# A twelve-slot state ring and the first mLSTM head prepared between the last projection steps

## What was changed

The ring has twelve slots, of which six are loaded early. The two new early slots lie in the memory of `x`, so `x` is stored to device memory (1.18 MB) ahead of the early loads and is loaded back when those slots' last states are stored. Head 0's queries, keys, values, gate rows and scores, and its first old-state products and outer products, come between the steps 26 to 31 of the projection; the spread gate rows of head 0 move to the other half of `bc`. The block diagonals are built in another order, and the queries wait for two of their signals, the keys for all five. Each ring slot's loads share a semaphore with earlier cache loads where there is one.

```diff
-C_SLOTS = 10
-C_EARLY = 4
+C_SLOTS = 12
+C_EARLY = 6
...
+USES_0 = USES[:5] + ["bc0", "bc1", "kt0", "kt1", "ks", "vt0", "vt1", "vs"] + USES[13:]
...
+        assert x_at == spare_at + 4 * slot and C_EARLY * slot <= 4 * slot + 4 * MT * T
...
+            sp.wait_ge(xin_ready, 3 * MT)
+            sp.wait_ge(sq_ready, 8 * 4 + 8)
+            sp.dma_start(kept_x, x.rearrange("p m t -> p (m t)")).then_inc(stored, 16)
+            for i in range(4):
+                c_load(i)
+            sp.wait_ge(stored, 32)
-            for i in range(C_EARLY):
+            for i in range(4, C_EARLY):
                 c_load(i)
             weight_rounds(STEP0[IN_C] // W_SLOTS + 1, STEP0[OUT_C] // W_SLOTS)
...
-            sp.wait_ge(c_out[6], 16 * len(range(6, NH * ITEMS, C_SLOTS)))
+            sp.wait_ge(c_out[8], 16 * len(range(8, NH * ITEMS, C_SLOTS)))
             weights_back(7)
+            for s in (4, 5):
+                sp.wait_ge(c_out[s], 16 * len(range(s, NH * ITEMS, C_SLOTS)))
+            sp.dma_start(x.rearrange("p m t -> p (m t)"), kept_x).then_inc(x_in[1], 16)
...  ScalarE, in the projection's loop
-                if g == G_PARTS + 6:
-                    gate_exps()
-                if g == G_PARTS + 7:
-                    qk(0)
-                if g == G_PARTS + 8:
-                    keys_by_token(0)
+                if g == UM * UNITS[IN_C] - 4:
+                    qk(0)
+                    gate_exps()
+                if g == UM * UNITS[IN_C] - 3:
+                    gate_taken()
+                    head_rows(0)
+                    keys_by_token(0)
+                    act.wait_ge(step_done, base + 29)
+                    own_keys(0)
+                if g == UM * UNITS[IN_C] - 2:
+                    exps(0)
+                    act.wait_ge(step_done, base + 30)
+                    values_by_token(0)
+            act.wait_ge(step_done, base + 31)
+            own_values(0, 0)
             act.wait_ge(out_taken, OUT0[OUT_C])
...  ScalarE, behind the heads
-            for i in (4, 5):
+            for i in (6, 7):
                 act.wait_ge(c_out[i], 16 * len(range(i, NH * ITEMS, C_SLOTS)))
...  VectorE, in the projection's loop
+                if g == UM * UNITS[IN_C] - 3:
+                    queries(0)
+                    arguments(0)
+                    dve.wait_ge(gcol_taken, 1)
+                    keys_low(0)
+                if g == UM * UNITS[IN_C] - 2:
+                    values_low(0)
+                    weights(0)
+                if g == UM * UNITS[IN_C] - 1:
+                    new_state(0, 0, 0)
+                    new_state(0, HALF_B, 0)
...  GpSimd
-                for i, which in enumerate((3, 1, 2, 0)):
+                for i, which in ((0, 3), (3, 0), (1, 1), (2, 2)):
...  TensorE
-                pe.wait_ge(bd_ready, 5 * h + 5)
+                pe.wait_ge(bd_ready, 5 * h + 2)          # qk
...
+                pe.wait_ge(bd_ready, 5 * h + 5)          # keys_by_token
...  TensorE, in the projection's loop
-                if g == G_PARTS + 7:
-                    qk(0)
-                if g == G_PARTS + 8:
-                    gate_columns()
-                    keys_by_token(0)
+                if g == UM * UNITS[IN_C] - 5:
+                    qk(0)
+                if g == UM * UNITS[IN_C] - 4:
+                    gate_columns()
+                    head_rows(0)
+                    keys_by_token(0)
+                if g == UM * UNITS[IN_C] - 3:
+                    values_by_token(0)
+                    scores(0)
+                if g == UM * UNITS[IN_C] - 2:
+                    pe.wait_ge(gcol_taken, 1)
+                    pe.wait_ge(out_taken, OUT0[IN_C] + g + 1)
+                    old_state(0, 0)
+                    outers(0, 0)
+            pe.wait_ge(out_taken, OUT0[OUT_C])
-            pe.wait_ge(gcol_taken, 1)
-            values_by_token(0)
-            head_rows(0)
-            scores(0)
```

More of the change, by code:

```diff
@@ L122 @@
         "bc0", "bc1", "sc", "nu0", "nu1", "n", "mean"]
+USES_0 = USES[:5] + ["bc0", "bc1", "kt0", "kt1", "ks", "vt0", "vt1", "vs"] + USES[13:]
+assert sorted(USES_0) == sorted(USES)
 VT_BANKS = (6, 7, 2, 3, 6, 7)
@@ L182, in program @@
         w_parts_end = o
+        x_at = o
         x, o = at("x", o, MT, T)
@@ L304, in program @@
         ew, o = at("ew", tail, 3 * P + NS)
+        vtk_s0, _ = at("vtk_s0", o, DH, parts=NS)
         hs_f, o = at("hs_f", o, CT, NS)
@@ L337, in program, with sample_vtk @@
         ps = ctx.enter_context(nc.psum_tensor("ps", [P, 8, 512], F32))
+        def sample_vtk(h):
+            return vtk_s if h else vtk_s0
         def qz_of1(h, e, b):
@@ L468, in program @@
         qs_ready = sem("qs_ready")
-        c_in = [sem(f"c_in{s}") for s in range(C_SLOTS)]
+        tile_in = kv_in + [sem(f"c_in{s}") for s in range(len(kv_in), C_SLOTS)]
         c_out = [sem(f"c_out{s}") for s in range(C_SLOTS)]
@@ L494, in program @@
         y1_ready = sem("y1_ready")
+        kept_x = nc.dram_tensor("kept_x", (P, MT * T), F32, kind="Internal").ap()
         block = ctx.enter_context(nc.Block())
@@ L516, in use, with use_name @@
         def use(h, name):
-            return len(USES) * h + USES.index(name)
+            return len(USES) * h + (USES if h else USES_0).index(name)
+        def use_name(u):
+            return (USES if u >= len(USES) else USES_0)[u % len(USES)]
         def reads(u):
-            by_dve = USES[u % len(USES)] in DVE_READS
-            n = sum(1 for j in range(u + 1) if (USES[j % len(USES)] in DVE_READS) == by_dve)
+            by_dve = use_name(u) in DVE_READS
+            n = sum(1 for j in range(u + 1) if (use_name(j) in DVE_READS) == by_dve)
             return (stage_read_v if by_dve else stage_read_a), n
@@ L563, in loads @@
         def loads(i):
-            return sum(1 for j in range(i % C_SLOTS, i + 1, C_SLOTS) if ORDER[j % ITEMS][0] < NB)
+            s = i % C_SLOTS
+            before = HALF_B * len(BY_SLOT[s]) if s < len(BY_SLOT) else 0
+            return tile_in[s], 16 * (before + sum(1 for j in range(s, i + 1, C_SLOTS) if ORDER[j % ITEMS][0] < NB))
         def store_cols(sp, out, src):
@@ L651, in c_load @@
                     src = A["C0"][b, h].rearrange("(t p) e -> p t e", p=P)
-                    sp.dma_start(cring[s], src[:, HD2 * half:HD2 * half + HD2]).then_inc(c_in[s], 16)
+                    sp.dma_start(cring[s], src[:, HD2 * half:HD2 * half + HD2]).then_inc(tile_in[s], 16)
             def c_store(i):
@@ L704, in _ @@
                 sp.wait_ge(c_out[s], 16 * len(range(s, NH * ITEMS, C_SLOTS)))
-            sp.wait_ge(stored, 16 * 9)
+            sp.wait_ge(stored, 16 * 10)
         @block.scalar
@@ L1067, in keys_by_token, with gate_taken @@
                                    ).then_inc(stage_read_a, 1)
[L1069 to L1086, removed]
-                if g == G_PARTS + 6:
-                    gate_exps()
-                if g == G_PARTS + 7:
-                    qk(0)
-                if g == G_PARTS + 8:
-                    keys_by_token(0)
[L1095 to L1102, removed]
+            def gate_taken():
+                act.wait_ge(gcol_ready, 1)
+                act.activation(tokg.rearrange("p a b -> p (a b)"), ps[:, 5, 0:4 * NH], ACT.Copy)
+                act.activation(tokg_s.rearrange("p a b -> p (a b)"), ps[0:NS, 5, 4 * NH:6 * NH], ACT.Copy)
+                act.activation(w3, ps[:, 5, 6 * NH:7 * NH], ACT.Copy, scale=DH ** -0.5)
+                act.activation(w3_low, ps[:, 5, 6 * NH:7 * NH], ACT.Copy, scale=sel3[:, 4:5])
+                act.activation(dcol[N_S:N_S + NB], ps[N_S:N_S + NB, 5, 7 * NH:8 * NH], ACT.Copy)
+                act.activation(seln, sel3[:, 8:], ACT.Copy).then_inc(gcol_taken, 1)
+                act.wait_ge(gcol_taken, 1)
             def own_keys(h):
@@ L1115, in values_by_token @@
                 src = staged(h, "vs")
-                act.activation(vtk_s, src[0:NS], ACT.Copy)
+                act.activation(sample_vtk(h), src[0:NS], ACT.Copy)
                 act.activation(vst[:, h % 2], src, ACT.Copy, scale=sel3[:, 5:6]).then_inc(vst_hi_ready, 1)
             def head_rows(h):
-                act.activation(bc[:, h % 2, 0:512], staged(h, "bc0"), ACT.Copy).then_inc(stage_read_a, 1)
-                act.activation(bc[:, h % 2, 512:NBC], staged(h, "bc1")[:, 0:NBC - 512], ACT.Copy
+                act.activation(bc[:, (h + 1) % 2, 0:512], staged(h, "bc0"), ACT.Copy).then_inc(stage_read_a, 1)
+                act.activation(bc[:, (h + 1) % 2, 512:NBC], staged(h, "bc1")[:, 0:NBC - 512], ACT.Copy
                                ).then_inc(stage_read_a, 1)
@@ L1209, in chunk @@
                         high_rows(h)
-            act.wait_ge(out_taken, OUT0[OUT_C])
-            own_keys(0)
-            values_by_token(0)
-            head_rows(0)
-            exps(0)
-            own_values(0, 0)
+            base = STEP0[IN_C]
+            act_hi(BEHIND, 0, base)
+            act_hi(BEHIND + 1, 0, base)
```

(87 more changed lines are left out.)

## The computation

```python
xm, z = split(rmsnorm(x) @ w_in, 2)              # 1024 -> 2 x 2048
xc = silu(causal_dwconv(xm, conv_buf))
q, k, v = block_diag(xc, wq), block_diag(xc, wk), block_diag(xm, wv)
gates = concat([q, k, v]) @ w_gate + b_gate
# per head, per sequence:
num = (w_intra * (q @ k.T)) @ v + w_inter * (q @ C)
C_new = decay * C + (k * w_state).T @ v          # 512 x 512, stored
y = (rms(num / den) * norm + skip * xc) * silu(z)
x = x + rmsnorm(y @ w_out)                       # the residual x from before the mixer
```

## Where the time went without the edit

| | before |
|---|---|
| median of 3 runs | 1113.0 us (1112.37 to 1114.51) |
| the profiled execution: its own time, its span | 1112.83 us, 1111.0 us |
| TensorE busy | 1057.6 us, 95% |
| VectorE, ScalarE, GpSimd busy | 653.9, 529.9, 184.2 us |
| chain that ended last | TensorE 80%, VectorE 9%, ScalarE 4%, GpSimd 2%, DMA 1% |
| loads of states and their landing | 64 of 512 KB, median 6.4 us |
| stores of sample states | 64 of 512 KB, median 7.2 us |

### Its profile

The page is one execution under the profiler, slowest core; times in us unless marked ns, Lnnn a source line. Parts: engine busy times, 40 slices in busy tenths (PEclk is TensorE's granted clock), DMA queues, the critical chain, the costliest instruction groups (busy, mean ns, idle before and its releaser), DMA issues.

```text
span 1111.0 us, 21578 instructions
## 1 busy us (share of the span) xinstructions
PE 1057.6 (95%) x8479; PEld 917.5 (83%) x8479; DVE 653.9 (59%) x960; ACT 529.9 (48%) x862; POOL 184.2 (17%) x250
## 2 busy tenths in 40 slices
PE   5999999899999999999899999899989999999995
PEld 5988787689999999998899955453529999999995
DVE  5567584643475543336896566868794485544333
ACT  5333654533566553435565344463624456553431
POOL 5134000000114220101400430412100104220100
PEclk9999999999999999999999999999989999999998
DMA  9799898999445445443743059999998535445531
GB/s 353 249 337 344 317 331 282 384 379 409 156 133 167 158 168 168 158 167 121 273 156 122 1 185 406 351 390 358 393 386 324 171 114 171 159 162 170 162 122 43
DMA packets 92763, 261.23 MB, mean 235 GB/s; under 512 B 8934, under 2 KB 10086, under 8 KB 92410
## 3 DMA queue, kind: packets, MB, share of 16 engines
q1 hardware_dynamic: 91818, 258.69, 65.3%
q0 software_dynamic: 432, 1.29, 0.4%
q10 hardware_dynamic: 432, 0.14, 0.0%
HBM read 218.36 MB, written 41.73 MB: 234 GB/s over the span
## 4 chain that ended last, share of the span: by engine, by line
PE 80%; DVE 9%; ACT 4%; POOL 2%; issue 2%; DMA 1%; SPq 1%; DVEq 0%; POOLq 0%; ACTq 0%
PE ps L2096 21%; PE ps L2098 20%; PE ps L2097 20%; PE ps L2208 2%; PE ps L2571 2%; PE ps L2610 2%; DMA w_raw<-in_weights 1%; PE ps L2596 1%; DVE cring L1787 1%; PE ps L2289 1%; PE ps L2463 1%; PE ps L2451 1%; PE ps L2190 1%; DVE x L1328 1%; DVE w_lo L1243 1%
## 5 line engine op out<-in xcount | busy, mean ns | idle before, releaser
L1243 DVE TENSOR_TENSOR w_lo<-w_raw,w_hi 128x1024 fp32r<-128x1024 f32 x232 | 286.1, 1239 | 211.5 <-ACT w_hi L718 210.4
L718 ACT ACTIVATE w_hi<-w_raw 128x1024 fp32r<-128x1024 f32 x232 | 242.4, 1054 | 212.5 <-PE ps L2098 172.3
L2096 PE MATMUL ps<-xin_hi,w_hi 128*128 128x288 f32 x1016 | 305.5, 301 | 14.9 <-DVE w_lo L1243 14.9
L2098 PE MATMUL ps<-xin_hi,w_lo 128*128 128x288 f32 x1016 | 302.7, 298 | 0.0
L2097 PE MATMUL ps<-xin_lo,w_hi 128*128 128x288 f32 x1016 | 301.9, 297 | 0.0
L2096 PEld LDWEIGHTS ps<-xin_hi,w_hi 128*128 128x128 f32 x1016 | 192.0, 189 | 27.0 <-DVE w_lo L1243 16.6
L2097 PEld LDWEIGHTS ps<-xin_lo,w_hi 128*128 128x128 f32 x1016 | 192.1, 189 | 0.7
L2098 PEld LDWEIGHTS ps<-xin_hi,w_lo 128*128 128x128 f32 x1016 | 191.4, 188 | 0.0
L2098 PE MATMUL ps<-hid_hi,w_lo 128*128 128x288 f32 x512 | 152.6, 298 | 0.0
L2096 PE MATMUL ps<-hid_hi,w_hi 128*128 128x288 f32 x512 | 151.3, 296 | 0.0
L2097 PE MATMUL ps<-hid_lo,w_hi 128*128 128x288 f32 x512 | 151.3, 296 | 0.0
(11 more groups left out here) (414 smaller groups left out, 1659.4 us busy)
## 6 DMA issues: line engine op xcount, KB each, us to landing
w_raw<-in_weights SPq DMA_DIRECT2D x232, 512.0 KB, 3.4
cring<-in_C SPq DMA_DIRECT2D x64, 512.0 KB, 6.4
out_Cs<-cring SPq DMA_DIRECT2D x64, 512.0 KB, 7.2
kv_a<-in_kv SPq DMA_DIRECT2D x56, 448.0 KB, 6.0
kv_b<-in_kv SPq DMA_DIRECT2D x52, 448.0 KB, 6.3
kv_w<-in_kv SPq DMA_DIRECT2D x20, 448.0 KB, 7.6
out_Cp<-cring SPq DMA_DIRECT2D x8, 512.0 KB, 7.2
out_v<-gaqkv SPq DMA_DIRECT2D x1, 1152.0 KB, 14.9
```

The source lines that it names most:

```text
L718: act.activation(w_hi[:, l % UM], w_raw[:, l % W_SLOTS], ACT.Copy).then_inc(hi_ready, 1)
L1243: dve.tensor_tensor(w_lo[:, l % W_SLOTS], w_raw[:, l % W_SLOTS], w_hi[:, l % UM], ALU.subtract).then_inc(lo_ready, 1)
L2096: pe.matmul(out, w_hi[:, j, ws], hi, start=start and kk == 0, stop=False)
L2098: last = pe.matmul(out, w_lo[:, l % W_SLOTS, ws], hi, start=False, stop=stop and kk == UK - 1)
```

## Measured

Run time stayed within half a per cent, up by 0.48%.

The changed kernel takes 1118.84 us (median of 15, 1116.13 to 1122.17) against 1112.84 us of the kernel before on the same chips (median of 15, 1109.12 to 1118.02): ratio 1.0048, 95% interval 1.0037 to 1.0059. It is slower by 0.48%, some 6 us in medians.

What follows compares the result with a forecast made beforehand. The prediction took TensorE to set the pace at two of the change's three places. Its terms, 5.5 - 1 - 3 - 1.5 + 0.5, summed to +0.5 us, so 1113.5 us, with a range of 1107.5 to 1119 us.

Steps and rivals of the forecast that it cites:

- The late weight tile: Early projection: 2.23 MB put ahead of the already late ninth weight tile costs 5.5 us, all on the path.
- Head 0 prepared between the last projection steps instead of behind them: Last projection steps: TensorE work moved there fills idle gaps while new ones arise, net about -1 us.
- The end of the recurrence: 820 to 830 us: last loads come late, so loads two items further ahead return about 3 us.
- The other order in which GpSimd builds the block diagonals: Two head boundaries: next head's queries start after half the 5.90 us GpSimd run; about -1.5 us in all.
- x loaded back and two weight buffers freed later: Loading x back and releasing two weight buffers later costs +0.5 us.
- the three gains: Head 0's move about -1 us, recurrence end about -3 us, other order of block diagonals about -1.5 us.
- the strongest way to a slower time: Late tile costs its 5.5 us in full, TensorE-bound recurrence's tail gives nothing back: about 1118.5 us; slower had chance 0.34.
- The ring of twelve: Recurrence: two more slots speed little in the middle, but earlier loads return about 3 us at the end.

## Afterwards

### Why the prediction was right on the cost and wrong on the gains

The main cause, stated outright: the change puts 2.23 MB of transfers (the store of x, two more states) ahead of the ninth and tenth weight tiles of the projection in SyncE's order, and the tenth was already what the projection waited for. It landed 5.7 us later, and the kernel became 6.0 us slower (1118.84 against 1112.84 us, ratio 1.0048, interval 1.0037 to 1.0059). Two runs close the case from both sides: the kernel before with nothing but two extra stores of x ahead of these tiles took 1119.15 us, and the changed kernel with the store and the two states moved behind the next eight tiles took 1112.31 us, both beside 1113.77 us of the kernel before.

The prediction summed to +0.5 us, 1113.5 us, with a range of 1107.5 to 1119 us that just holds the result: 5.3 us above the sum and 0.2 us below the range's end, it is held by the width of the range and not by the sum. The terms, one by one:

- The late weight tile, +5.5 us from 2.23 MB at 407 GB/s, all of it on the path: right in mechanism and size (5.7 us at the tile, 5.3 us where VectorE writes the projection's first row of `z`). The prediction took the tile that landed at 541.08 us for the ninth; it is the tenth (ScalarE started on the ninth at 539.81 us). The same bytes stand ahead of both, so the sum does not change. The Trainium skill, page "DMA: Bandwidth & Descriptors", section "Queues, rings and completion order", says that on each engine descriptors are consumed in ring order. The trace agrees: the tenth tile, issued at 535.28 us behind six states, took 10.35 us to land, where such a tile takes 3.4 us in the median.
- Why the late tile cost no more than that, though the waits of TensorE for low parts of weights grew from 3.3 to 6.9 us and its next step ran at half the clock (24 matmuls at 0.24 us where 0.13 is usual): VectorE, not TensorE, sets the pace behind the tile (4.86 of 5 us busy from 550 to 555 us, 19.54 of 20 us from 560 to 580 us). Before, TensorE waited 1.68 us for VectorE two steps later; after the slow step it did not wait there, so most of the slow step was hidden behind convolutions that were due anyway.
- Head 0 prepared between the last projection steps instead of behind them, -1: no gain that the runs resolve. It came out as +0.4 us in the trace from the first `z` row to the second pair of renewed states (76.5 us before, 76.9 us after), and as nothing in time (with this part and the other order of the diagonals alone the kernel took 1113.93 us, the kernel before 1113.77 us beside it; the ratio's interval, 0.9988 to 1.0018, would still hold a gain of 1 us). TensorE's work only changes places; of the gaps some went and some came, and a stretch at a lower clock (0.66 for 5 us before, a mean of 0.91 over 20 us after) moved along with the work.
- The end of the recurrence, -3: this step failed. The prediction read idle TensorE at a mean clock of 0.67 from 820 to 830 us, beside DMA engines at 406 GB/s, as loads that come late, which two more ring slots would bring sooner. The same stretch had VectorE busy 9.19 of 10 us. The last load was issued 2.5 us sooner after the change, in a kernel that by then ran 4.6 us late, and the end of the recurrence stayed as it was: TensorE idles 1.7 us from 825 to 830 us, the granted clock is 0.50 behind it, VectorE is busy 5.00 of 5 us, mostly renewing states at 1.28 us each. A full DMA share beside a full engine does not say which of the two is waited for; the list of waits does, and there TensorE waited for VectorE's renewals (1.7 us from 815 to 840 us before, 2.2 us after). That VectorE is the limit there is read from the traces; no run made its renewals shorter. The Trainium skill, page "Perfetto Trace Analysis", section "Optimization Strategy" under "Identifying Performance Opportunities", says that a kernel may have regimes in which the most contended engine changes. The trace after the change agrees: from 860 to 880 us TensorE is busy 20.00 and VectorE 8.49 of 20 us, from 825 to 830 us TensorE 3.31 and VectorE 5.00 of 5 us.
- The other order in which GpSimd builds the block diagonals, so that the next head's queries could start after half of them, -1.5: this step failed too. The GpSimd run of 5.9 us is on the chain, but TensorE does not wait for its signals. It waits for the sums of squares (`qf`) that stand behind the whole run in GpSimd's order: 1.58 us before, 1.59 us after. Reordering inside the run cannot help what waits for its end.
- x loaded back and two weight buffers freed later, +0.5: 0.2 us at most. Against the trace before, the output projection begins 4.8 us later, where the recurrence ran 4.6 us late, and the first residual row behind it, which needs the reloaded x, is added 4.8 us later as well.

With the three gains at zero the prediction's own cost gives 1113 + 5.5 = 1118.5 us, which it named as the strongest way to a slower time. That the gains are missing shows without the cost too: they and the reload of x were to bring 5 us, and with the store and the two states behind the next eight tiles the changed kernel was 2.3 us faster than the kernel before at most (ratio 0.9992, interval 0.9979 to 1.0005). The ring of twelve shows no gain: through the recurrence, up to a pair of states renewed at 824.67 us before and 829.25 us after, the shift between the two traces stays at 4.6 us, pair after pair. What the gains of head 0's move could be with the clock held up, and whether the deeper ring pays once VectorE's renewals are shorter, stays open.

### What to carry to other kernels

When a queue of transfers is in order, price every prefetch by what stands behind it: bytes ahead of a tile that is already late were paid in full here, with 5.8 us at the tile and 5.4 us in the kernel's time for 2.36 MB, and the change's own 2.23 MB cost nothing that the runs resolve behind the next eight tiles. Before crediting a gain to a row of the chain, look at who waits next and for which signal, and at every engine's busy time in that row. Taking away one wait uncovers the next: with the two tiles sent ahead of the store they were early, yet of TensorE's two waits of 1.7 us each, one stayed whole and 0.8 us of the other, both now for VectorE, whose convolutions stand ahead of the low parts.

### What the runs showed of the hardware that had not been expected

In the changed kernel, after a standstill of TensorE that took up the stretch from 545 to 550 us, the granted clock was 0.50 from 550 to 555 us and 0.84 in the next 5 us, then 1.00 from 560 to 620 us. The same fall to 0.50, behind the same standstill, came in the kernel before with the two extra stores of x. In neither case did it add to the delay of the tenth tile (5.7 and 5.8 us): with the 1.1 us of the profiled execution's early start counted, VectorE wrote the first `z` row 5.3 and 5.4 us later.
